# A two-layer streaming encoder on one core: ScalarE's squares of the next block moved ahead of its weight splits, the sums of x interleaved with unit splits, and the attention maxima put back to back

### What does this kernel compute?

```python
def sqrelu_mlp(x, w_up, w_down):
    return jnp.square(jax.nn.relu(x @ w_up)) @ w_down
...
        x = x + rmsnorm(h, p['g_mix_post'][l])
        f = sqrelu_mlp(rmsnorm(x, p['g_ffn_pre'][l]), p['w_up'][l], p['w_down'][l])
        x = x + rmsnorm(f, p['g_ffn_post'][l])
...
    p = jax.nn.softmax(jnp.where(allowed, s, NEG_INF), axis=-1)
    w = p[:, 0] - lam * p[:, 1]
    return jnp.einsum('bhqk,bkhe->bqhe', w, v.astype(jnp.float32))
```

### Which lines change?

In `group` (ScalarE) the split of a hidden slab, `inner_hi(j + 1, ..., d)`, stands ahead of the split of a weight unit instead of behind it. At the start of an MLP the four rounds of the sums of x, which stood together ahead of the split of unit u5, are spread between the tiles and the splits, on ScalarE and VectorE alike; the split of u6 moves from behind the sums of weights to a place between tiles 12 and 14. In the attention, `att_max(t, 1)` stands directly behind `att_max(t, 0)`, ahead of the share of the tile before.

```diff
@@ ScalarE, start of an MLP
                     if t == 6:
                         split_hi(1, u0 // 2 + 1, g0 + 8)
+                        mixed_hi(0)
                         take_rms(("b0", "b2")[l], "x2")
                     std_tile(t)
                 split_hi(0, u0 // 2 + 2, g0 + 9)
-                for kk in range(4):
-                    mixed_hi(kk)
-                    if kk < 3:
-                        std_tile(9 + kk)
+                mixed_hi(1)
+                std_tile(9)
                 split_hi(1, u0 // 2 + 2, g0 + 12)
-                for t in range(12, 15):
-                    std_tile(t)
+                mixed_hi(2)
+                std_tile(10)
+                std_tile(11)
+                mixed_hi(3)
+                std_tile(12)
+                split_hi(0, u0 // 2 + 3, g0 + 15)
+                std_tile(13)
+                std_tile(14)
                 for v in (1, 0, 2, 3):
                     sum_hi(0, v)
-                split_hi(0, u0 // 2 + 3, g0 + 15)
@@ ScalarE, group
                     for d in range(4):
-                        split_hi(d % 2, 2 * j + (ud // 2 + 1 + d // 2), 24 * j + (gd + 6 * d + 6))
                         if d == 0:
                             act.wait_ge(mm_done, 24 * j + gd)
                         inner_hi(j + 1, 1 - odd, d)
+                        split_hi(d % 2, 2 * j + (ud // 2 + 1 + d // 2), 24 * j + (gd + 6 * d + 6))
@@ VectorE, start of an MLP
                     if t == 6:
                         split_lo(1, u0 + 4)
+                        mixed_sums(0)
                         token_var(name, "x2")
+                        mixed_lo(0)
                     std_tile(t)
                 split_lo(0, u0 + 5)
-                for kk in range(4):
-                    mixed_sums(kk)
-                    if kk < 3:
-                        std_tile(9 + kk)
-                    mixed_lo(kk)
+                mixed_sums(1)
+                std_tile(9)
+                mixed_lo(1)
                 split_lo(1, u0 + 6)
...
+                mixed_lo(3)
+                std_tile(13)
+                split_lo(0, u0 + 7)
+                std_tile(14)
                 weight_sums(0)
                 for i, v in enumerate((1, 0, 2, 3)):
                     sum_lo(0, i, v)
-                split_lo(0, u0 + 7)
@@ VectorE, attention
                         att_max(t, 0)
+                        att_max(t, 1)
                     if m - 1 < TPT and not (first and m < 1):
                         att_share(Tile(q, m - 1))
-                    if m < TPT:
-                        att_max(t, 1)
-                    if m - 1 < TPT and not (first and m < 1):
                         att_combine(Tile(q, m - 1))
```

More of the change, by code:

```diff
@@ L2189, in mlp @@
                         split_lo(1, u0 + 4)
+                        mixed_sums(0)
                         token_var(name, "x2")
+                        mixed_lo(0)
                     std_tile(t)
                 split_lo(0, u0 + 5)
-                for kk in range(4):
-                    mixed_sums(kk)
-                    if kk < 3:
-                        std_tile(9 + kk)
-                    mixed_lo(kk)
-                split_lo(1, u0 + 6)
-                for t in range(12, 15):
-                    std_tile(t)
+                mixed_sums(1)
+                std_tile(9)
+                mixed_lo(1)
+                split_lo(1, u0 + 6)
+                mixed_sums(2)
+                std_tile(10)
+                mixed_lo(2)
+                std_tile(11)
+                mixed_sums(3)
+                std_tile(12)
+                mixed_lo(3)
+                std_tile(13)
+                split_lo(0, u0 + 7)
+                std_tile(14)
                 weight_sums(0)
```

### What did one profiled run look like?

The page is one execution under the profiler, slowest core; times in us unless marked ns, Lnnn a source line. Parts: engine busy times, 40 slices in busy tenths (PEclk is TensorE's granted clock), DMA queues, the critical chain, the costliest instruction groups (busy, mean ns, idle before and its releaser), DMA issues.

```text
span 2766.2 us, 43169 instructions
## 1 busy us (share of the span) xinstructions
PE 2603.0 (94%) x16709; PEld 2504.9 (91%) x16709; DVE 1426.0 (52%) x2543; ACT 923.0 (33%) x1720; POOL 59.7 (2%) x59
## 2 busy tenths in 40 slices
PE   8998988989999999999999999989989999999998
PEld 7998978989999999999998777768889999999998
DVE  5323664755555343448413666673765555443446
ACT  4102334534444111114223455553434444111113
POOL 0000000000000000000000000000000000000000
PEclk9999998999999999999999999999999999999999
DMA  3325542123333322221243212220113334322221
GB/s 123 98 95 134 152 127 67 38 63 113 98 100 127 111 78 92 90 72 54 87 136 97 63 55 63 64 77 23 47 63 111 100 98 129 111 80 91 92 73 67
DMA packets 290048, 246.01 MB, mean 89 GB/s; under 512 B 18504, under 2 KB 270880, under 8 KB 289936
## 3 DMA queue, kind: packets, MB, share of 16 engines
q1 hardware_dynamic: 236504, 191.10, 22.5%
q10 hardware_dynamic: 53432, 53.38, 5.9%
HBM read 175.65 MB, written 68.72 MB: 88 GB/s over the span
## 4 chain that ended last, share of the span: by engine, by line
PE 70%; issue 15%; DVE 8%; ACT 5%; DMA 1%; SPq 1%; ACTq 0%; POOL 0%; DVEq 0%; POOLq 0%
PE PS L519 21%; PE PS L521 20%; PE PS L520 20%; PE PS L997 3%; ACT P L1635 2%; PE PS L1030 2%; PE PS L1016 1%; DVE WL L1707 1%; DVE X L1741 1%; DVE AS L2322 1%; ACT WH L1142 1%; DVE Y L1739 1%; DVE HL L2185 1%; PE PS L949 1%; DVE XL L1730 0%
## 5 line engine op out<-in xcount | busy, mean ns | idle before, releaser
L519 PE MATMUL PS<-XH,WH 128*128 128x352 f32 x2928 | 965.7, 330 | 53.4 <-DVE WL L1707 27.1
L521 PE MATMUL PS<-XH,WL 128*128 128x352 f32 x2928 | 947.0, 323 | 0.0
L520 PE MATMUL PS<-XL,WH 128*128 128x352 f32 x2928 | 946.2, 323 | 0.0
L519 PEld LDWEIGHTS PS<-XH,WH 128*128 128x128 f32 x2928 | 555.7, 190 | 62.3 <-DVE WL L1707 29.4
L520 PEld LDWEIGHTS PS<-XL,WH 128*128 128x128 f32 x2928 | 556.7, 190 | 0.0
L521 PEld LDWEIGHTS PS<-XH,WL 128*128 128x128 f32 x2928 | 555.3, 190 | 0.0
L1142 ACT ACTIVATE WH<-WR 128x1024 fp32r<-128x1024 f32 x180 | 191.1, 1062 | 883.6 <-PE PS L521 665.7
L1707 DVE TENSOR_TENSOR WL<-WR,WH 128x1024 fp32r<-128x1024 f32 x180 | 219.8, 1222 | 215.1 <-ACT WH L1142 215.0
L519 PE MATMUL PS<-HH,WH 128*128 128x352 f32 x872 | 285.4, 327 | 13.1 <-DVE HL L2185 12.7
L521 PE MATMUL PS<-HH,WL 128*128 128x352 f32 x872 | 283.6, 325 | 0.0
L520 PE MATMUL PS<-HL,WH 128*128 128x352 f32 x872 | 282.6, 324 | 0.0
(11 more groups left out here) (280 smaller groups left out, 3312.9 us busy)
## 6 DMA issues: line engine op xcount, KB each, us to landing
h_s<-HO SPq DMA_DIRECT2D x192, 176.0 KB, 1.9
WR<-in_w_up SPq DMA_DIRECT2D x64, 512.0 KB, 4.5
WR<-in_w_down SPq DMA_DIRECT2D x64, 512.0 KB, 3.5
STG<-h_s SPq DMA_DIRECT2D x32, 528.0 KB, 4.4
proj_s<-STG ACTq DMA_DIRECT2D x24, 528.0 KB, 2.7
WR<-in_w_in_a SPq DMA_DIRECT2D x24, 512.0 KB, 3.8
SQ<-h_s SPq DMA_DIRECT2D x16, 528.0 KB, 4.4
WR<-in_w_kv SPq DMA_DIRECT2D x16, 512.0 KB, 4.1
```

Of the source, the lines that this page charges most:

```text
L519: pe.matmul(out, lh, rh, start=start, stop=False, skip_group_check=skip)
L520: pe.matmul(out, lh, rl, start=False, stop=False, skip_group_check=skip)
L521: return pe.matmul(out, ll, rh, start=False, stop=stop, skip_group_check=skip)
```

### How long did it take before?

| | |
|---|---|
| median of 3 runs | 2771.59 us (2770.79 to 2775.42) |
| profiled execution | 2768.3 us, span 2766.2 us |
| PE busy | 2603.0 us, 94% of the span |
| PE weight load busy | 2504.9 us, 91% |
| DVE busy | 1426.0 us, 52% |
| ACT busy | 923.0 us, 33% |
| mean granted TensorE clock | 0.978 of full speed |

### What was expected?

TensorE, busy for 94% of the span, was taken as the bound. The terms 27.8 + 5.9 + 5.9 + 1.0 = 40.6 us, off the profiled 2768.3, gave 2727.7, or 2731 for a median; range 2719 to 2743.

### Did it help?

| | before | after |
|---|---|---|
| median | 2771.19 us (4 runs, 2770.6 to 2775.42) | 2727.12 us (4 runs, 2726.02 to 2728.55) |
| profiled execution, span | 2768.3, 2766.2 us | 2726.02, 2724.0 us |
| mean granted TensorE clock | 0.978 | 0.979 |

The account below looks back on a forecast made before the run.

Parts of the forecast that it names:

- Squares ahead of the split: Groups 1 to 7 of each MLP: TensorE's waits for the fourth slab go, 27.8 us, and slow stretches, 5.9 us.
- the first term: Starts of groups 1 to 7 in each MLP: the waits on XL and HL go, worth 27.8 us.
- The slow stretches, taken as caused by the waits: In four of fourteen groups, matmuls at TensorE's lower clock level vanish with the waits: 1.5 us each, 5.9 us.
- The cover that was counted: In the groups, ScalarE reaches the fourth slab six tiles, or 72 matmuls, earlier: 11.5 us.
- rival 3: In the groups, slabs land too late behind the reordered weight splits: slower, 2775 and more; chance 0.03.
- Sums of x between the splits: Start of an MLP: the 8.49 us wait goes, about 5.5 us appears at the third product; two MLPs gain 5.9 us.
- rival 1: Start of an MLP: the wait goes altogether because u7 lands early enough, 19.9 us instead of 5.9, 2717; chance 0.12.
- Maxima back to back: Attention: the second maximum starts 0.32 us earlier, gaining 0.12 us in one tile per head, 1.0 us in all.
- one such tile in each of eight heads: Attention: only a head's sixth tile gains, 0.12 us each, 1.0 us in all.
- The cost that the prediction weighed and left out of the sum: Attention: the combine directly behind its share costs VectorE 0.13 us in each of 72 tiles, 9.4 us, none counted.
- the 3.3 us that were added for a median: Whole kernel: the median of the runs lies 3.3 us above the profiled execution, so 2727.7 became 2731.

Follow-up runs that it names:

- e2_sums: The kernel before with only the interleaved sums of x and the moved split of u6 at the start of an MLP: 2767.42 us, ratio 0.9987.
- e3_maxima: The kernel before with only the two attention maxima back to back: 2768.99 us, ratio 0.9982.
- e7_both: The changed kernel with the sums copied out of PSUM right behind them and the split of u6 behind tile 14: 2712.86 us, ratio 0.9781.

### Why was the prediction right?

**Squares ahead of the split: mechanism right, size a little low.** The waits went, and the clock came back with them: 33.7 us were counted (27.8 + 5.9), 37.9 measured. The step that was mis-sized is the first term, in which a wait was priced at its idle time. Two groups from the same matmul to the same matmul, in the changed kernel and, with two waits and no slow stretch between them, in the kernel before:

```profile
2419.15 0.32 PE L519 MATMUL PS<-HH,WH 128*128 128x352 f32 x1
...
2511.55 0.32 PE L519 MATMUL PS<-HH,WH 128*128 128x352 f32 x1
```

```profile
2448.28 0.43 PE L519 MATMUL PS<-HH,WH 128*128 128x352 f32 x1 [1.98 <-DVE HL L2185]
2448.55 0.32 PE L520 MATMUL PS<-HL,WH 128*128 128x352 f32 x1
...
2545.18 0.43 PE L519 MATMUL PS<-HH,WH 128*128 128x352 f32 x1 [1.98 <-DVE HL L2185]
```

That is 92.40 against 96.90: 4.50 for two waits, 2.25 each and not 1.98. The missing 0.27 can be read off the rows. A matmul is shown for 0.32 us while the next starts 0.16 after it, so the idle time begins 0.16 late; and behind the wait the second matmul comes after 0.27 (2448.55 - 2448.28) instead of 0.16, another 0.11. Fourteen times 0.27 is 3.8 of the 4.2 that were missing. The slow stretches, taken as caused by the waits, are gone from the groups in all nine traces without the waits, and stand there 4 or 5 times in each of the three with them (before, e2_sums, e3_maxima).

The cover that was counted, 11.5 us, held. In the changed kernel the fourth slab's high part is begun 11.7 us ahead of the first matmul that uses it, against 0.4 before (993.07 for 993.51, when TensorE came to want it):

```profile
975.69 1.07 ACT L1473 ACTIVATE HH<-SC 128x1056 fp32r<-128x1056 f32 x1
```

```profile
987.42 0.32 PE L519 MATMUL PS<-HH,WH 128*128 128x352 f32 x1
```

No TensorE wait on WL or on a slab's landing appeared in the groups, so rival 3 had nothing to stand on.

**Sums of x between the splits: right by step, and near in size.** The wait of 8.49 us went, one of 5.73 and 5.29 came at the third product (5.5 were predicted), followed by slow matmuls as was taken (12 in the first MLP, 15 in the second). 5.9 us were counted, 2.46 + 2.98 = 5.4 measured; e2_sums gave 3.9 and the changed kernel run again 4.5, with slow stretches of up to 18 matmuls. For rival 1, the wait going altogether, two more edits were needed, and e7_both shows what they bring: 2712.86, somewhat below the 2717 that rival 1 was priced at.

**Maxima back to back: mechanism and sign right, size too low.** The term that was mis-sized is "one such tile in each of eight heads". The prediction put 0.12 us into a head's sixth tile, and there it came, as 0.16. The scores of the seventh tile, which wait for the exponentials of the sixth, start 0.92 us after the matmuls ahead of them before, and 0.76 us after:

```profile
1675.53 0.83 PE L1030 MATMUL PS<-VV,TT 128*128 128x128 f32 x6
1676.45 1.77 PE L997 MATMUL PS<-KK,QQ 64*128 64x512 f32 x8
```

```profile
1653.59 0.83 PE L1030 MATMUL PS<-VV,TT 128*128 128x128 f32 x6
1654.35 1.77 PE L997 MATMUL PS<-KK,QQ 64*128 64x512 f32 x8
```

But the same is gained at the fourth and the fifth tile, 0.06 and 0.11 us, and the three make nearly all of the 0.34 of a head. These two were missed since the list of waits names none that short. In the fifth tile ScalarE's second exponential had waited for the second maximum (kernel before):

```profile
1582.49 0.79 ACT L1635 ACTIVATE P<-PS,AS 128x640 f32<-128x640 f32 x1 [0.17 <-DVE AS L2322]
```

and after, with both maxima in one row on VectorE, it follows its forerunner at once:

```profile
1560.98 0.20 ACT L1639 ACTIVATION_READ_ACCUMULATOR P<-PS,AS 128x1 f32 x1
1561.07 0.79 ACT L1639 ACTIVATE P<-PS,AS 128x640 f32<-128x640 f32 x1
```

```profile
1559.43 1.55 DVE L2333 TENSOR_REDUCE AS<-PS 128x1 f32<-128x640 f32 x2 [0.78 <-PE PS L1006]
1560.90 0.15 DVE L2306 RECIPROCAL AS<-SM 128x1 f32<-128x1 f32 x1
1561.09 0.22 DVE L2308 SCALAR_TENSOR_TENSOR AS<-SM,AS,lam 128x1 f32<-128x1 f32 x1
1561.34 0.75 DVE L2313 SCALAR_TENSOR_TENSOR P<-P,AS 128x512 f32<-128x512 f32 x1
```

The cost that the prediction weighed and left out of the sum is in these rows too: the combine starts 0.03 us after the end of the share that it needs (1561.09 + 0.22), where before it started 0.08 us ahead of the end of the maximum in front of it, and so in every one of the 71 or 72 tiles that can be read. The Trainium skill, VectorE: DVE Perf Modes, section "The DRAIN you can't avoid", has a semaphore between chained operations cost nothing extra; the rows have some 0.1 us for it. It lay in VectorE's idle time and cost TensorE nothing: a head became shorter.

**What the sum left out.** The stretch between the two MLPs lost 2.29 us although its eight heads gained 2.7. The longest lines of TensorE's waits there are the same in both kernels; one wait, for the first combine, grew from 1.0 to 2.1. What differs is behind which waits TensorE runs slowly: in the changed kernel there is one slow head more, and slow matmuls stand at 1507.97 to 1510.96 and between 1972.3 and 1975.4, where the kernel before has none. So 1.7 us net of heads and that wait were gained, and some 4 us lost to slow matmuls. Whether the new order brings them is not settled. The seven traces with it take 748.78 to 751.56 us for the stretch, the five with the old order 747.16 to 753.42: in the whole stretch the edit's gain can't be seen.

The sum itself came nearer than its terms, and that is partly luck. 4.2 us more in the groups and 3.3 less here (-2.3 where +1.0 was counted) nearly cancel. 1.15 more is the earlier start of u4, in front of everything that was changed; in the twelve traces u4 starts between 584.80 and 590.23. 0.5 less are the starts of the MLPs. The rest of the 4 us between 2731 and the median comes from the 3.3 us that were added for a median over the profiled execution, where 1.1 were measured after.

### What carries over to other kernels?

A long list of waits on a side engine is no measure of what they cost: of VectorE's 382 us only the last wait of each block counted, and moving one of four slabs gave all of the gain. Price a wait of a pipelined engine from one instruction to the same one a period later, not from the idle time that is shown. And where a stall goes, work out the chain behind it to the next instruction that is late: it told 5.5 us here, and its last links (a copy behind three tiles, a split ahead of a tile, a result behind sums that wait for a load) were each an order of work: with all three changed no wait was left there.

### What did the runs show of the hardware?

TensorE's slow stretches stand behind its waits, but a wait of a given length does not always bring one. Counted over the starts of the MLPs and their groups 1 to 7 in the twelve profiled executions (before and after among them), a stretch of 8 to 19 matmuls some 0.29 us apart (1.2 GHz, where 0.16 apart is 2.4 GHz) followed none of 26 waits of 1.1 to 1.4 us (24 of them at u4), 16 of 46 waits of 1.7 to 2.0 us, beginning up to 1.6 us after the wait's end, and all 18 waits of 3.5 to 8.5 us, then at once. One in three of the middle ones, and not the same ones in each execution, fits the spread of several us between runs of one kernel. What decides it at a given wait stays open.
